# A query projection over 132 token columns in place of 256

## What was changed

The moving operand of the query product is cut from the last 256 tokens of the window to the last 132: 4 halo tokens and the 128 own ones. The PSUM view shrinks with it, and the taps read at the new offsets.

```diff
+HALO = 4
...
-        q_ps = pair3[:, HALF:HALF + 2 * P]
+        q_ps = pair3[:, HALF:HALF + HALO + P]
...
                 def query_tap(h):
                     act.wait_ge(projected[1], q_unit(h)[1] + 1)
-                    nc.scalar.activation(queries[:, h, :], q_ps[:, P:2 * P], ACT.Copy,
+                    nc.scalar.activation(queries[:, h, :], q_ps[:, HALO:HALO + P], ACT.Copy,
...
                         col = dn_col(i, Q_J, h)
-                        nc.vector.scalar_tensor_tensor(out=queries[:, h, :], in0=q_ps[:, P - i:2 * P - i],
+                        nc.vector.scalar_tensor_tensor(out=queries[:, h, :], in0=q_ps[:, HALO - i:HALO + P - i],
...
                     for d in range(KT):
                         for n, (w, hh) in enumerate(((w_hi, hT_hi), (w_hi, hT_lo), (w_lo, hT_hi))):
-                            mm = nc.tensor.matmul(q_ps, w[buf][:, d * P:(d + 1) * P], hh[:, d, OWN - P:S],
+                            mm = nc.tensor.matmul(q_ps, w[buf][:, d * P:(d + 1) * P], hh[:, d, OWN - HALO:S],
                                                   start=(d == 0 and n == 0), stop=(d == KT - 1 and n == PASSES - 1))
```

## The computation

```python
def causal_dwconv(x, w):
    K = w.shape[0]                                  # 4 taps
    xp = jnp.pad(x, ((0, 0), (K - 1, 0), (0, 0)))
    y = xp[:, 0:S] * w[0]
    for j in range(1, K):
        y = y + xp[:, j:j + S] * w[j]
    return y
...
h = rmsnorm(x, norm_w)
proj = jnp.einsum('bsd,de->bse', h, w_in)
...
qkv = jax.nn.silu(causal_dwconv(dn_qkv, dn_conv_w)).astype(f32)
q, k, v = jnp.split(qkv, [DN_KEY_DIM, 2 * DN_KEY_DIM], axis=-1)
q = l2norm(q.reshape(B_, S_, DN_HEADS, DN_HEAD_K)) * (DN_HEAD_K ** -0.5)
```

## Where the time went without the edit

| | |
|---|---|
| time, median of 3 | 628.4 us (625.02 to 651.22) |
| profiled execution, its span (slowest core) | 622.2 us (cores: 618.1 to 622.2) |
| TensorE matmul (PE) busy | 545.4 us, 88% |
| TensorE weight load (PEld) busy | 416.5 us, 67% |
| VectorE (DVE) busy | 402.5 us, 65% |
| ScalarE (ACT) busy | 340.6 us, 55% |
| GpSimd (POOL) busy | 264.3 us, 42% |
| chain that ended last | PE 45%, DVE 34%, ACT 9%, POOL 6% |
| mean granted TensorE clock by core | 0.944 to 0.952 |

### One profiled run, no edit

One profiled execution on the slowest core, in us unless ns is written; L12 is line 12 of the kernel. 1 busy time (PEld: TensorE's weight loads), 2 busy tenths in 40 slices (PEclk: granted clock), 3 DMA queues, 4 the chain that ended last, 5 costly groups with the idle time before them and its releaser, 6 DMA issues.

```text
span 622.2 us, 8691 instructions; the slowest of 8 cores (618.1 to 622.2 us)
## 1 busy us (share of the span) xinstructions
PE 545.4 (88%) x3270; PEld 416.5 (67%) x3270; DVE 402.5 (65%) x696; ACT 340.6 (55%) x528; POOL 264.3 (42%) x217
## 2 busy tenths in 40 slices
PE   3769999899999989869978799999999999998773
PEld 1235778788777866556646576887877878787551
DVE  1895667977798997766757776655456465545323
ACT  3642475574566455747757569366555554545531
POOL 0856242443344547967999731132213031223340
PEclk9769999999999999988979899999999999896887
DMA  8402435643655313031211111213211410140200
GB/s 212 178 0 69 122 119 143 173 135 106 154 176 137 94 44 84 1 136 50 58 42 42 52 60 41 75 44 83 74 45 44 117 47 4 41 136 35 101 2 34
DMA packets 38457, 51.49 MB, mean 83 GB/s; under 512 B 25552, under 2 KB 27024, under 8 KB 38416
## 3 DMA queue, kind: packets, MB, share of 16 engines
q1 hardware_dynamic: 38416, 50.94, 28.5%
HBM read 47.22 MB, written 3.70 MB: 82 GB/s over the span
## 4 chain that ended last, share of the span: by engine, by line
PE 45%; DVE 34%; ACT 9%; POOL 6%; issue 4%; DMA 1%; SPq 0%; DVEq 0%; ACTq 0%; POOLq 0%
PE pp L1445 10%; PE pair L1637 4%; DVE keys L1020 4%; PE pp L1423 4%; PE pair L1539 4%; PE pair L1461 3%; PE pair L1743 3%; DVE work L1137 3%; DVE work L992 3%; PE pp L1566 3%; PE pair L1759 3%; PE pair L1764 2%; POOL dg_inv L415 2%; DVE w_lo L1011 2%; DVE work L1074 2%
## 5 line engine op out<-in xcount | busy, mean ns | idle before, releaser
L572 POOL TENSOR_TENSOR w_lo<-w_raw,w_hi 128x1024 fp32r<-128x1024 f32 x33 | 80.9, 2452 | 170.0 <-ACT w_hi L664 167.6
L1423 PE MATMUL pp<-hT_hi,w_hi 128*128 128x512 f32 x256 | 105.2, 411 | 7.3 <-DVE hT_lo L1000 3.4
L1423 PE MATMUL pp<-hT_hi,w_lo 128*128 128x512 f32 x256 | 103.1, 403 | 0.0
L1423 PE MATMUL pp<-hT_lo,w_hi 128*128 128x512 f32 x256 | 101.3, 396 | 0.0
L572 POOL TENSOR_TENSOR w_lo<-work,w_hi 128x1024 fp32r<-128x1024 f32 x16 | 38.3, 2394 | 98.4 <-ACT w_hi L664 98.4
L842 ACT ACTIVATE work<-pair 128x128 f32<-128x128 f32 x64 | 17.8, 278 | 92.1 <-PE pair L1759 92.0
L1423 PEld LDWEIGHTS pp<-hT_hi,w_hi 128*128 128x128 f32 x256 | 49.0, 191 | 26.5 <-POOL hT_lo L579 6.9
L664 ACT ACTIVATE w_hi<-w_raw 128x1024 fp32r<-128x1024 f32 x41 | 43.1, 1052 | 29.9 <-PE pp L1423 14.4
L1423 PEld LDWEIGHTS pp<-hT_hi,w_lo 128*128 128x128 f32 x256 | 49.7, 194 | 10.1
L1423 PEld LDWEIGHTS pp<-hT_lo,w_hi 128*128 128x128 f32 x256 | 49.0, 191 | 10.6 <-issue 1.2
L1445 PE MATMUL pp<-hT_hi,w_hi 128*128 128x512 f32 x128 | 54.9, 429 | 0.7 <-DVE work L1056 0.7
(11 more groups left out here) (225 smaller groups left out, 1280.1 us busy)
## 6 DMA issues: line engine op xcount, KB each, us to landing
work<-in_w_o SPq DMA_DIRECT2D x11, 512.0 KB, 3.8
grams<-in_xT SPq DMA_DIRECT2D x8, 512.0 KB, 11.8
w_raw<-in_w_k SPq DMA_DIRECT2D x8, 512.0 KB, 4.7
w_raw<-in_w_z SPq DMA_DIRECT2D x8, 512.0 KB, 5.2
work<-in_w_z SPq DMA_DIRECT2D x8, 512.0 KB, 3.7
work<-gc_rows SPq DMA_DIRECT2D x8, 512.0 KB, 6.6
w_raw<-in_w_x SPq DMA_DIRECT2D x8, 512.0 KB, 4.6
w_raw<-in_w_v SPq DMA_DIRECT2D x8, 512.0 KB, 3.6
```

What stands on the lines that cost most here:

```text
L572: nc.gpsimd.tensor_tensor(w_lo[buf][:], w_raw[RAWS[unit][0]][:], w_hi[buf][:].bitcast(F32), ALU.subtract).then_inc(lo_split[buf], 1)
L1423: mm = nc.tensor.matmul(dst[:, cols], w[buf][:, d * P:(d + 1) * P], h[:, d, cols], start=(r == 0), stop=(r == PASSES * KT - 1))
```

## A guess before measuring

The prediction took the key and query stage's path to swing between TensorE and the two elementwise engines, with the query projection wholly on it. It forecast 628.4 - 1.4 = 627 us, range 619 to 651.

## Timing with the edit

Slower: a run takes 0.63% more time than it did.

The changed kernel took 633.01 us (median of 20 runs, 626.62 to 649.25) against 627.28 us for the kernel before on the same chip. The ratio is 1.0063, with a 95% interval of 1.0039 to 1.0087; it leaves out the runs in which a die ran over 1% longer at a lower clock or the time was over 1.5% above the fastest, which both medians contain, and the means over cores further down leave out pairs of cores (0 and 1, 2 and 3, and so on) whose clocks over the whole span were both under 0.92, as occur with every width. So the kernel became slower by about 0.6%, some 4 us. The prediction had it 1.4 us faster.

What follows compares the result with a forecast made beforehand.

Steps and rivals of the forecast that it cites:

- The streamed columns don't set the pace: Query matmuls: spacing falls from about 0.130 only to 0.12 us or stays, not to the 0.082 us that streaming would give.
- That the weight load does: Query matmuls: each one's own load of 128 weight columns takes some 110 ns, nearly filling the 130 ns spacing.
- The prediction's other support: Float32 products behind 128 weight columns: 64 streamed columns take 299 ns, not shorter than 128 at 276 ns.
- The size of the gain at full clock: Query product over eight heads: shorter matmul spacing saves 0 to 2 us in all, 1.4 us in the sum.
- That nothing else changes: Query product: no matmul count, weight load or transfer changes, and ScalarE and VectorE read the same 128 columns; no cost given.
- Its strongest way to the other side: Query product: short float32r matmuls run in two records each, 25 us more, about 651 us; slower by over 2%: 0.29.

## Afterwards

### Why the prediction was wrong

**The main cause.** With 132 streamed columns in each query matmul, TensorE's granted clock falls from 2.4 to 1.2 GHz in stretches of the key and query stage, and a fall halves the pace of everything on TensorE, the untouched key matmuls too (16 of them: 3.71 us at full clock, 5.18 us around a fall on the profiled core). There two falls cost 4.9 us. The cause was isolated by changing the number of columns alone: with 192 or 240 columns the query matmuls follow each other at practically the same distance as with 132, yet the clock stayed up on all eight cores or on seven of them, and the time was 0.9973 and 0.9967 of that before; with 132 the time was 1.0064 and six or seven of eight cores fell; with 68 columns it was 1.0205 and all eight fell. That is one profiled execution of each kernel (two with 132 columns), but the clock over the whole span, averaged over the cores of all runs, says the same: it is 0.947 with 192, 240 and 256 columns, 0.941 with 132 and 0.926 with 68. A shift of later work by the shorter query product is ruled out as the cause, since 192 and 240 columns bring practically the same shift (the 24 matmuls take 2.90 and 2.92 us, with 132 columns 2.87, before 3.11).

**The balance.** Where the clock stays up, the 24 query matmuls of a head take 0.24 us less than before (3.11 - 2.87) and the 16 key matmuls behind them 0.04 us more (3.71 against 3.67), so a turn is 0.20 us shorter. Seven of the eight query products stand on the chain of the kernel before, which makes 7 x 0.20 = 1.4 us. With 192 columns, which have this gain (0.19 us a turn) and no falls, the mean core span, over all runs, was 619.8 us against 620.9 before. With 132 columns it was 623.7 us, 3.9 us more than with 192. In the profiled executions the five turns from the third head's query product to the eighth's took 104.4 and 104.6 us on the mean core with 132 columns and 101.0 with 192, so 3.4 to 3.6 of the 3.9 us are lost in these turns, where the falls are. With 68 columns the same five turns took 111.0 us, 10.0 more than with 192, of 12.7 us in the mean core span. The time counts the slowest of eight cores, and the falls hit the cores unevenly: with 132 columns the spans of one run go from 617.0 to 629.7 us. Against the kernel before the mean core was 2.8 us longer with 132 columns, the slowest one 4.4 us (630.0 against 625.6).

**The streamed columns don't set the pace: right. That the weight load does: supported, not isolated.** The prediction argued, from loads of 32 and 128 columns (108 and 191 ns), that the load of 128 weight columns takes about 110 ns and that the distance between matmuls would fall only from 0.13 to 0.12 us or stay. It fell from 0.120 (0.130 by the chain before, with the end counted in) to 0.111, and it is 0.111 with 192 and with 68 columns as well. At 1.2 GHz matmuls of 132 and of 68 columns both follow at 0.213 us, although at that clock the 512-column matmuls take 0.427/512 us = 0.83 ns a column, by which 132 columns would take 110 ns. Every run kept the loads of 128 columns, so that it is the load, and not another cost of each such matmul, is argued: the float32 products of the kernel before that load and stream only 32 columns take 1.09/32 = 0.034 us a record in the timeline, which speaks against a fixed cost of 0.11 us for every matmul, though both numbers of columns are smaller there.

```profile
363.85 1.09 PE L1566 MATMUL pp<-xx,grams 32*32 32x32 f32 x32
```

The prediction's other support, that a float32 record with 64 streamed columns (299 ns) is not shorter than one with 128 (276 ns), shows nothing: a record lasts 0.28 us with 68, 132 and 256 columns alike, while the distance does change at 256. The Trainium skill, page "TensorE: Matmul & The Clock Gate", section "LDWEIGHTS (loading the stationary operand)", says that a load's time follows its number of columns, and gives columns/1.2 in ns; for 128 columns that is an estimate of 107 ns. The distance of 0.111 us at 2.4 GHz agrees with it; at 1.2 GHz the distance is 0.213 us, twice as much, and the measurement decides.

**The size of the gain at full clock: right.** The prediction gave 0 to 2 us in all and put 1.4 us into its sum. The chain gives 1.4 us, and the mean core span with 192 columns fell by 1.1 us. That the two figures of 1.4 agree is partly luck, as the prediction worked from a distance of 0.130 us, which had the end of the product counted in and was 0.120.

**That nothing else changes: wrong, and this failed the forecast.** The prediction said that the change touches nothing but the streamed columns, and its sum took the durations read at 2.4 GHz for given, so it put the cost of a lower clock at nothing. The mean clock of each core (0.944 to 0.952) stood in the table before, and on all cores but one this stage ran at 1.00; the prediction never asked what the change does to that. The missing term comes to about 5 us in the time: the 4 us by which the kernel became slower and the 1.4 us that the shorter pace saves. The Trainium skill, same page, section "What's actually happening", says that the engine's clock is gated between 1.2 and 2.4 GHz by how busy it has lately been. The trace agrees on the two levels, and the runs show that cutting streamed columns, with the engine's records about as dense as before (busy for 101.24 us of the stage's 108 on the profiled core, against 101.15 before), is enough to bring the lower one more often.

**Its strongest way to the other side: wrong.** The prediction feared that short float32r matmuls would run like plain float32, in two records each, for 25 us more. Each leaves one record, 0.111 us from the next; there is no such price at 132 columns, nor at 68. The direction that this rival named came true, by another mechanism and a sixth of its size.

### What to carry to other kernels

When matmuls keep their distance whatever they stream, as here with loads of 128 weight columns under about 192 streamed ones, columns cut from the moving operand save almost nothing; price such a change by the distance between matmuls at a neighbouring width and by the load. Then ask what it does to TensorE's clock: where a stage holds 2.4 GHz with waits in it, columns that look wasted may be what keeps it there. One fall costs more than all the shorter matmuls saved: the two on the profiled core cost 1.6 and 3.3 us, and the eight heads together gained some 1.4 us. On a kernel timed by the slowest of eight cores, look at the granted clock of every core in the stage, not at the profiled core alone; here a width between (192) kept the shorter pace without the falls, with 0.9973 of the time before, an interval (0.9926 to 1.0020) that includes no gain.

### What the runs showed of the hardware that was not expected

- The clock fell while the busy share of the matmul records gave no sign: the core with the lowest clock with 68 columns was busy for 101.43 us of 108, against 102.35 us on one that never fell before the change. Records also get longer at 1.2 GHz (0.42 us against 0.28), and at either clock the duration of a record hides how little it streams.
- A wait is not what sets off the falls with 132 columns. On the profiled core one fall came half a microsecond behind a wait of 1.68 us, the other 2.5 us behind a wait of 0.82 us, as long as in turns without a fall. The kernel before kept its clock behind waits of 1.54 and of 2.23 us, and fell behind one of 3.44 us, where 256-column matmuls followed at 0.213 us from the second on. Its cores 4 and 1:

```profile
163.32 0.39 PE L1461 MATMUL pair<-hT_hi,w_hi 128*128 128x256 f32 x1 [2.23 <-POOL w_lo L572]
163.54 0.28 PE L1461 MATMUL pair<-hT_lo,w_hi 128*128 128x256 f32 x1
163.66 0.28 PE L1461 MATMUL pair<-hT_hi,w_lo 128*128 128x256 f32 x1
```

```profile
122.88 0.58 PE L1461 MATMUL pair<-hT_hi,w_hi 128*128 128x256 f32 x1 [3.44 <-POOL w_lo L572]
123.25 0.41 PE L1461 MATMUL pair<-hT_lo,w_hi 128*128 128x256 f32 x1
123.47 0.41 PE L1461 MATMUL pair<-hT_hi,w_lo 128*128 128x256 f32 x1
```

- The falls differ from core to core and from run to run without a cause that the traces show. With the same 132 columns, one profiled core went through the stage at 1.00 and another at 0.95.
- The response to the width is not even: 192 and 240 columns are alike, 132 costs 0.9% against them, 68 some 2.3%. Which feature of the work the clock follows between 132 and 192 columns was not tried. One other thing changes there: the streamed slice starts at column 892 or 956 with 132 and 68 columns, and at a multiple of 16 with 192, 240 and 256. The step from 132 to 68 leaves that as it is and still adds 1.4%, so the number of columns counts; for the step from 192 to 132 the two are not separated.
